# Three residual buffers, layer 1 of a block one stage later, three mixer slots in the dense ring, and casts ahead of other dense slots

**Trace summary.** The page is one execution under the profiler, slowest core; times in us unless marked ns, Lnnn a source line. Parts: engine busy times, 40 slices in busy tenths (PEclk is TensorE's granted clock), DMA queues, the critical chain, the costliest instruction groups (busy, mean ns, idle before and its releaser), DMA issues.

```text
span 2408.1 us, 38385 instructions; the slowest of 8 cores (2361.9 to 2408.1 us)
## 1 busy us (share of the span) xinstructions
PE 1957.3 (81%) x11356; PEld 1030.7 (43%) x11356; DVE 1533.0 (64%) x3139; ACT 990.4 (41%) x1767; POOL 229.2 (10%) x253
## 2 busy tenths in 40 slices
...
GB/s 189 217 148 154 102 108 131 183 113 237 162 166 179 232 201 217 239 189 139 216 217 109 135 164 132 187 243 209 97 227 224 240 197 241 248 204 235 233 239 189
DMA packets 130628, 451.07 MB, mean 187 GB/s; under 512 B 50432, under 2 KB 70016, under 8 KB 83584
## 3 DMA queue, kind: packets, MB, share of 16 engines
...
## 4 chain that ended last, share of the span: by engine, by line
PE 52%; DVE 20%; DMA 13%; issue 9%; ACT 4%; SPq 2%; DVEq 1%; ACTq 0%; POOLq 0%
PE pd L552 20%; PE pd L816 15%; PE pm L619 5%; PE pm L552 4%; DVE FR L1398 3%; DMA wb<-wD 2%; DMA wM<-wb 2%; DMA h<-xT 2%; DMA wD<-wf 2%; DMA wD<-wb 1%; DVE FR L1585 1%; PE pn L564 1%; DVE hnM L1504 1%; DVE tD L1398 1%; SPq L2227 1%
## 5 line engine op out<-in xcount | busy, mean ns | idle before, releaser
L552 PE MATMUL pd<-hnD,wD 128*128 128x512 bf16 (+2 forms) x3040 | 614.7, 357 | 33.0 <-ACT rr L1259 12.6
L816 PE MATMUL pd<-hid,wD 128*128 128x512 bf16 (+2 forms) x2560 | 516.2, 358 | 13.2 <-DMA wD<-wb 6.0
L552 PEld LDWEIGHTS pd<-hnD,wD 128*128 128x128 bf16 x3040 | 297.9, 100 | 309.8 <-issue 98.9
L816 PEld LDWEIGHTS pd<-hid,wD 128*128 128x128 bf16 x2560 | 253.7, 100 | 242.7 <-issue 63.3
L1259 ACT ACTIVATE rr<-pd 128x512 bf16<-128x512 f32 (+2 forms) x320 | 167.3, 531 | 263.9 <-PE pd L552 212.1
L552 PE MATMUL pm<-hnM,wM 128*128 128x512 bf16 (+2 forms) x1120 | 232.6, 363 | 36.9 <-DVE hnM L1504 14.5
L619 PE MATMUL pm<-wM,hnM 128*128 128x512 bf16 x816 | 199.7, 395 | 71.2 <-DMA wM<-wf 48.7
L1398 DVE TENSOR_TENSOR tD<-pd,rsD 128x512 f32<-128x512 f32 (+2 forms) x240 | 146.3, 612 | 139.0 <-PE pd L816 109.8
L1242 ACT ACTIVATE sqD<-h 128x512 bf16<-128x512 f32 (+2 forms) x200 | 113.4, 569 | 272.1 <-DVE h L1402 156.4
L1398 DVE TENSOR_TENSOR hid<-rr 128x512 bf16<-128x512 bf16 (+2 forms) x160 | 67.6, 423 | 175.9 <-ACT rr L1259 175.7
L552 PEld LDWEIGHTS pm<-hnM,wM 128*128 128x128 bf16 x1120 | 111.5, 101 | 148.8 <-issue 62.4
...
## 6 DMA issues: line engine op xcount, KB each, us to landing
...
```

The source lines that it names most:

```text
L552: mm = pe.matmul(ps[0:m, 0:n], w[:, k, o:o + m], src[:, k, so:so + n], start=(k == 0), stop=(k == nk - 1))
L816: mm = pe.matmul(ps[:, 0:n], w[:, k, :], hid[:, k, 0:n], start=(k == 0), stop=(k == 15))
```

**Old kernel.**

- median of 3 runs: 2391.96 us (2390.71 to 2396.93)
- profiled execution: 2409.67 us
- its span on the slowest core: 2408.1 us
- TensorE busy: 1957.3 us (81%)
- VectorE busy: 1533.0 us (64%)
- ScalarE busy: 990.4 us (41%)
- DMA traffic: 451.07 MB, mean 187 GB/s
- cast into wD, wM, wb (software DMA): 32, 13 and 8 of 1024 KB
- mean granted TensorE clock of the slowest core: 0.909

**Reference program.**

```python
def trunk(x, p, pos, ab_state, cd_state, prm):
    ...
    for i in range(DEPTH):
        j = i // 2
        hn = rmsnorm(h, prm['norm_mix'][i])
        if i % 2 == 0:
            out, *st = ab_mixer(hn, pos, conv_s[j], C_s[j], n_s[j], m_s[j], ret_s[j],
            ...
        else:
            out, *st = cd_mixer(hn, lb_all[i], hgrn_s[j], s5r_s[j], s5i_s[j],
            ...
        h = h + out
        hn = rmsnorm(h, prm['norm_ff'][i])
        h = h + jnp.matmul(jnp.square(jax.nn.relu(jnp.matmul(hn, prm['w_ff1'][i]))), prm['w_ff2'][i])
        gate = jax.nn.sigmoid(jnp.matmul(rmsnorm(h, prm['norm_ple'][i]), prm['w_ple_gate'][i]))
        h = h + gate * jnp.matmul(p[i], prm['w_ple_proj'][i])
    y = rmsnorm(h, prm['norm_final'])
```

**Change tried.**

- `FLOW`, one list now for mixer and dense parts, is (0,0), (1,0), (2,0), (0,1), (1,1) and then as before: layer 1 of block 0 comes after layer 0 of block 2.
- h has three buffers, the third of 384 tokens; block 2 has 384 tokens and block 3 has 512. Blocks 0, 2 and 4 load their input once, straight into h; 1 and 3 twice as before.
- Mixer slots 3, 4 and 5 go through the dense ring in block 0. The dense ring's first loads stand at the start.
- The casts straight to `wb` are other twelve dense slots: four behind the first four retention projections of stage 0 (`AHEAD0`), eight behind groups of four feed-forward tiles of the dense part (1,0) (`AHEAD1`), each with a semaphore of its own, and from a lane k of their own.
- The scratch for software DMA is set to 4096.
- The four sequences in `ORDER` for TensorE, ScalarE, VectorE and SyncE, and that of GpSimd, are new throughout; they are left out below, as are the edits that only replace `h[b % 2]` by `h[b % 3]`.

```diff
-SBS = [(0, 512, False), (512, 512, False), (1024, 512, False), (1536, 384, False), (1920, 128, True)]
+SBS = [(0, 512, False), (512, 512, False), (1024, 384, False), (1408, 512, False), (1920, 128, True)]
...
-EARLY = range(RING["D"], RING["D"] + 8)
+AHEAD0 = (('f2', 0, 5), ('f2', 0, 7), ('pg', 0, 0), ('pg', 0, 1))
+AHEAD1 = (('f1', 1, 1), ('f1', 1, 3), ('f2', 1, 1), ('f2', 1, 3), ('f1', 1, 5), ('f1', 1, 7), ('f2', 1, 5), ('f2', 1, 7))
+LENT = (("m", 3), ("m", 4), ("m", 5))
 ENDN = (64, 48, 16)
+FLOW = [(0, 0), (1, 0), (2, 0), (0, 1), (1, 1), (3, 0), (2, 1), (4, 0), (3, 1), (4, 1)]
...
+    for c in range(8):
+        out += [(("rq", b, c), 3.4 * f, (("m", 4 + c // 4),))]
+        if b == 0 and c < len(AHEAD0):
+            out += [(("pc", AHEAD0[c], "rq", b, c), 0.0, ())]
...
+        for j in range(16):
+            out += [(("f1", b, L, hf, j), 2.1 * f, (("f1", L, hf * 4 + j // 4),))]
+            k = 4 * hf + j // 4
+            if (b, L) == (1, 0) and j % 4 == 3 and k < len(AHEAD1):
+                out += [(("pc", AHEAD1[k], "f1", b, L, hf, j), 0.0, ())]
...
-        if b + 2 < NB:
-            out += [(("hx", b + 2), 0.0, ())]
+        if b == 0:
+            out += [(("hx", 3), 0.0, ())]
...
+def ring_of(lane, name, b):
+    return "D" if b == 0 and name in LENT else lane
+def cast_ahead(name, b):
+    return b == 0 and name in AHEAD0 + AHEAD1
+def written(name, b):
+    return b == 0 and name[0] != "s5" and not cast_ahead(name, b)
...
-    order_d = [(0, 0), (1, 0), (0, 1), (2, 0), (1, 1), (3, 0), (2, 1), (4, 0), (3, 1), (4, 1)]
-    order_m = [(0, 0), (1, 0), (0, 1), (2, 0), (1, 1), (3, 0), (2, 1), (4, 0), (3, 1), (4, 1)]
     flat = []
     for ph in range(11):
-        d = dense(*order_d[ph - 1]) if ph > 0 else []
+        d = dense(*FLOW[ph - 1]) if ph > 0 else []
         m = []
         if ph < 10:
-            b, L = order_m[ph]
+            b, L = FLOW[ph]
             m = mixer_a(b) if L == 0 else mixer_c(b)
...
-    for pos, (X, step, used) in enumerate(flat):
+    for pos, (lane, step, used) in enumerate(flat):
         for name in used:
+            X = ring_of(lane, name, step[1])
             k = current.get(name)
             if k is None or step[1] != k[1]:
                 i = len(seq[X])
                 seq[X].append((name, step[1]))
                 current[name] = (i, step[1])
                 begun[(X, i)] = pos
-            last[(X, current[name][0])] = pos
+            last[(ring_of(lane, name, step[1]), current[name][0])] = pos
...
-    steps = [("hx", 0)]
+    steps = []
     steps += [("ld", "M", i) for i in range(RING["M"])]
-    before, early = {}, list(EARLY)
+    steps += [("ld", "D", i) for i in range(RING["D"])]
+    before = {}
     for (X, i), pos in begun.items():
-        if seq[X][i][1] == 0 and seq[X][i][0][0] != "s5" and not (X == "D" and i in EARLY):
+        if written(*seq[X][i]):
...
-            if x[0] == "M" and len(early) > 0:
-                steps += [("pc", early.pop(0)) for _ in range(min(2, len(early)))]
-        if step == ("mp", 0, 7):
-            steps += [("ld", "D", i) for i in range(RING["D"])]
...
-    nc = bass.Bass("TRN2", target_bir_lowering=False)
+    nc = bass.Bass("TRN2", target_bir_lowering=False, dynamic_dma_scratch_size=4096)
...
-        early_cast = [counter("ec%d" % i, 16) for i in range(2)]
-        x_in, hx_in = [counter("x_in%d" % i, 16) for i in range(2)], [counter("hx_in%d" % i, 16) for i in range(2)]
+        early_cast = {name: counter("ec_%s%d%d" % name, 16) for name in AHEAD0 + AHEAD1}
+        x_in, hx_in = [[counter("x_in%d%d" % (i, j), 16) for i in range(2)] for j in range(3)], counter("hx_in", 16)
...
-        h = [sb_("h%d" % i, [128, 8, TM]) for i in range(2)]
+        h = [sb_("h%d" % i, [128, 8, n]) for i, n in enumerate((512, 512, 384))]
...
+        def xin(b):
+            return xf if b in (1, 3) else h[b % 3]
...
-                act.activation(q[:, 0:n], (xf if L == 0 else h[b % 2])[:, c, 0:n], AF.Square).then_inc(*A.up())
+                act.activation(q[:, 0:n], (xin(b) if L == 0 else h[b % 3])[:, c, 0:n], AF.Square).then_inc(*A.up())
...
-                hc = h[b % 2][:, c, 0:n]
+                hc = h[b % 3][:, c, 0:n]
                 if c == 0 and L == 0:
-                    dve.wait_ge(*at("hx", b))
+                    if b in (1, 3):
+                        dve.wait_ge(*at("hx", b))
+                    else:
+                        yield
+                        dve.wait_ge(*at("x", b, 0))
+                        dve.wait_ge(*at("x", b, 1))
...
-                elif b > 1:
-                    yield
-                    sp.wait_ge(*at("Y", b - 2, 3))
-                    sp.wait_ge(*at("ze", b - 2))
+                elif b == 3:
+                    yield
+                    sp.wait_ge(*at("Y", 1, 3))
+                    sp.wait_ge(*at("ze", 1))
+                elif b == 4:
+                    for k in range(4):
+                        yield
+                        sp.wait_ge(*at("y_out", 1, k))
                 for i in range(2):
-                    sp.dma_start(out=xf[:, 4 * i:4 * i + 4, 0:NT], in_=D["xT"][512 * i:512 * i + 512, tok0:tok0 + NT].rearrange("(c p) t -> p c t", p=128)).then_inc(*x_in[i].up())
-                    mark(x_in[i], "x", b, i)
+                    sp.dma_start(out=xin(b)[:, 4 * i:4 * i + 4, 0:NT], in_=D["xT"][512 * i:512 * i + 512, tok0:tok0 + NT].rearrange("(c p) t -> p c t", p=128)).then_inc(*x_in[b % 3][i].up())
+                    mark(x_in[b % 3][i], "x", b, i)
             def hx(b):
                 tok0, NP, has_s, NT = sizes(b)
-                if b == 1:
-                    for k in range(4):
-                        yield
-                        sp.wait_ge(*at("rows", k))
-                elif b > 1:
-                    for k in range(4):
-                        yield
-                        sp.wait_ge(*at("y_out", b - 2, k))
-                sp.dma_start(out=h[b % 2][:, :, 0:NT], in_=D["xT"][:, tok0:tok0 + NT].rearrange("(c p) t -> p c t", p=128)).then_inc(*hx_in[b % 2].up())
-                mark(hx_in[b % 2], "hx", b)
+                for k in range(4):
+                    yield
+                    sp.wait_ge(*(at("rows", k) if b == 1 else at("y_out", 0, k)))
+                sp.dma_start(out=h[b % 3][:, :, 0:NT], in_=D["xT"][:, tok0:tok0 + NT].rearrange("(c p) t -> p c t", p=128)).then_inc(*hx_in.up())
...
-            def pc(i):
-                name, b = seq["D"][i]
+            def pc(name, *pace):
                 n = SLOTS[name]
-                pool.dma_start(out=wb[ROW[name]][:, 0:n], in_=D["wf"][ROW[name]][:, 0:n]).then_inc(*early_cast[i % 2].up())
-                mark(early_cast[i % 2], "wo", "D", i)
+                pool.wait_ge(*at(*pace))
+                pool.dma_start(out=wb[ROW[name]][:, 0:n], in_=D["wf"][ROW[name]][:, 0:n]).then_inc(*early_cast[name].up())
+                mark(early_cast[name], "wo", *where[(name, 0)])
```

More of the change, by code:

```diff
@@ L60 @@
 NWB = len(SLOTS)
-LANES = "DMQHefbc"
+LANES = "DMQHefbck"
 ORDER = {
     "pe":
[L66 to L74, removed]
-    "act":
[L76 to L82, removed]
-    "dve":
[L84 to L91, removed]
@@ new lines @@
+        "97f12k2H213e33b11c123M16Q6M3Q15M5Q2D3QD9M32D2MD2MD3MD39M5QD3Q27D16M5QD3QM5D38M5QD3Q11D21M5QD3Q27D9M5Q3D3Q20D3M6D2M2D7M5Q4MDM5Q2M10DM4D7M5D7M20D6M10D2M"
+        "6D3M3D2M6DM4DM5DM5D5MD7MD4MD8M2D5M4D6M3D3MD2M2D2MD2M5D4M2D2M7DM9D4M6D3M3D3M3DM15D7M7D4M2DM11D6M4DM5D2M10DM19DM8DMD2M2D12M18D4MD2MD4MD4MD2MD4MD2M4D5M7D"
+        "6MD4M4D2M11D2M5DM2D2M3D2M6D4M3D2M3DM5D4M4DM9DM2DM5D3M2DM8D7M2DM5D3M10DM25D6M3D4M7DM11DM5D8MD17MD6MD6M4D5M4D10M4D4M2D2M2D2M16D2M5D3M6D2M6D3M3D2M16D4M19"
+        "D5M4D6M2DM2D3M2D8M5D5MD4M3D7M6D6M2DM21D5MDMD2M2DM2DMDMDM4D3M3DM12DM4D5MD2MD8MD2MD8MD6MD2M3D5M7D6M2D3MD2MD2MD2M17D7M2D4M3D2M2DMD4M6D7M6D4M16DM19D6M6D4M"
@@ new lines @@
+        "8DMDM3D2M3D4M2D2MDM5D2MD7M5DM11D2MD4MD2M2D3MD2M4D6MD2M2D2M2D4M8D2M8D2M2D2M2D3MDMDMD5MDM6D3M4D5M2D3MD4MD3M13D4M4D2M2DMD3M6D9M3DM6D4M2D3MD3M16D7MDMDM10D"
+        "7M26D5M12D3MD3M2D11MD2M4D4MD4MDM3D9M20D4MD5M2D7MDM4D7M2D3M2D2MD2M2D2M5D7M7D4M6DM7D2M4D3M3DM6D7M13D3M6D2M25D6M9D4M12DM13DM10D2M2D6M4D9M20DM4DM2D3M2D5M2"
+        "D4M2DMD3M2D2M4D3MD2M25D7M3DM3DM2DM36D3M10D4M7D2M20D7M4D5MDMD5M5D7M13DMD3M7DM4D6M3D4M4DMDM3D2MD6MD7M2D4MDMDM18D8M3DM6D9M9D8M7DM9D7M2DM14D7M186D",
+    "act":
+        "97f12k2H33b213e11c3MQ2MQ4M2QM3Q2MQ26M2Q4MQ6M2Q6MQ2M2Q3M2Q6M2QM2Q15MQ3M2Q7MQ7M2Q5MQ9M2Q5M4QMQ3M5Q6M2D10MD8M9DM2D3MD16M4QMDMQ10D8M5Q37M5Q19D19M4QMD2MQ3M"
+        "DM5DMD9M4Q3MQ4M5DM4D3M2DM4Q2M2D3M3Q8D2M5DMD2MDM3D5M2D2M5DM10D28M9DMDM2D8MD2M2D2M2D2M2DM5D15MD2MDM2D11MDM7D6M16D2M13D2M8D3M2D24M9DM3D2MDMDM5D6MD3MD2M2D"
+        "2MD3MD2MDM2D2MD3MD3MD6M2DM3D8M2DM2D2M4DM9D4M5D2M15D2M2D29M9DM3D2MDMDM2D10MD3M3D2MD2M2D2MDMDM2D3MD5MDMD4MD2M2D6M4DM6D4M6DM5D4M2D2MD5M2D5MDMDM2DMD2M5D6M"
+        "3DM2DM9D32M9DM2D2M2DMDM3D8M2D2MD2MD2MDM2D10MD2MD3MD9MD3M3D4M5D2M19D2M2D2M4D3MD3MD4M2D4MD3M3D3MDM2D2M2D2M3D6M2D2MD2MD3MD2MD24M11D4M2DM2D3M3D4M2DMDMD4M2"
```

(70 more changed lines are left out.)

14 lines of the change are left out of this document (6 added, 8 removed).

**Predicted.** The prediction took TensorE to bound most of the span, except the first stage, where DMA engines are busy and TensorE does little. Its terms, 30 + 15 + 8 - 10 = 43 us of 2392, gave about 2350 us, range 2305 to 2400.

**Outcome.** Slower: a run takes 1.3% more time than it did.

| | before | after |
|---|---|---|
| median of 4 runs | 2391.34 us | 2425.03 us |
| ratio, 95% interval | | 1.0129 [1.0094, 1.0164] |
| span of the slowest core, profiled execution | 2408.1 us | 2426.8 us |
| spans of all cores | 2361.9 to 2408.1 us | 2390.0 to 2426.8 us |

The change makes the kernel 1.3% slower, about 31 us.

What follows compares the result with a forecast made beforehand.

Steps and rivals of the forecast that it cites:

- the gains of the first stage: Mixer of block 0 alone, to about 245 us: 30 us of cast waits and 15 us of chain pieces counted as saved.
- Waits for casts of mixer slots in the first stage: First stage: three mixer slots find empty dense buffers at once, saving 30 of TensorE's 48.2 us of cast waits.
- The SyncE queue and the table store: First stage's chain: a table store holding SyncE's queue 25.49 us and one landing in 15.96 us; 15 of 41 us saved.
- The end of the second stage: Weight store and block 1 residual on the chain: fewer second x loads and layer 1 moved later save 8 us.
- Four fewer dense slots ready when block 0 reaches its dense layer: Block 0's dense layer: four fewer slots are ready and their casts come through the ring, costing about 10 us.
- The strongest way to the other side: Block 0's dense slots, second and fifth stage: smaller scratch delays some 32 ring casts 2 us each, 2410 us; slower chance 0.13.
- Moving 128 tokens between blocks: Blocks 2 and 3: moving 128 tokens from block 2 to block 3 changes no total.

**Why the prediction was wrong.**

The prediction was 2350 us, a gain of 43 us. Measured was a ratio of 1.0129 [1.0094, 1.0164] to the kernel before, a loss of about 31 us (the medians are 2425.03 and 2391.34 us). Two steps failed: the gains of the first stage were added up as if they reached the end, and the cost of the casts ahead where they were put was no term at all.

**The main cause.** The eight casts of later dense slots, which the change issues as whole-row transfers from one table in DRAM to the other during the dense part of block 1, go out in packets of 32 KB that hold a DMA engine for a median of 4.5 us each. The loads of the dense ring pass the same engines in packets of 8 KB (0.31 us). Where four casts follow each other in 25.5 us, a load issued among them takes 41.1 us instead of 6.0, and TensorE stands still on all eight cores for 14.4 to 21.7 us near 780 to 811 us. Beside the first four it stands still for 6.0 to 14.6 us. All casts ahead, in the same order, cut into packets of 4 KB bring the kernel from a ratio of 1.0129 to 1.0030 [1.0011, 1.0049]. At both places no wait of 4 us or more is then left, but for one of 4.7 us on one core. Another stop, of 9.1 us in the mean, comes up between 741 and 765 us, for a load issued before the next cast ahead. Issuing the last four further apart, in their long packets, brings the ratio to 1.0062 [1.0034, 1.0091], and the stop near 780 us is gone. TensorE's waits for loads of the dense ring from 620 to 900 us, in the mean of the eight cores, go with it: 2.2 us before, 28.9 after, 13.4 with short packets, 9.9 with the last four spread. So cutting the packets alone takes away about three quarters of the loss. The volume has a share that can't be split off: in short packets the casts still hold 46% of the engines' time near 780 us, and a load there still takes up to 25.5 us.

**The second cause.** On TensorE, ScalarE and VectorE the new order puts the dense part of block 0 and the mixer of block 1 in long runs, one after the other. With the same turns dealt finely among each other, that dense part ends 8 us earlier (618 instead of 626 us). Alone this moves the ratio only to 1.0103 [1.0062, 1.0145], an interval that overlaps the one without it; together with the last four casts spread it takes the ratio to 0.9987 [0.9962, 1.0012], clear of the 1.0062 [1.0034, 1.0091] of spread casts alone. No run has the dealt turns together with short packets.

**Point by point.**

- *Waits for casts of mixer slots in the first stage, 30 us to be saved.* The mechanism was right. On core 1 TensorE waited 41.3 us for `wM<-wf` before 270 us, the largest of its waits there; in the kernel after this wait (41.3 us, where 30 was counted) is not among the seven largest (all for VectorE, 27.9 us and less), and casts into the mixer ring land after 19.3 us instead of 26.5. The last gate transposes of the first mixer end at 231 us instead of 270 in the median of the eight cores, 39 us earlier (43 on core 1).
- *The SyncE queue and the table store, 15 us of 41.* The two pieces of the chain, 25.49 and 15.96 us, are 11.03 and 15.49 us on the slowest core after, 15 us less (a further SyncE piece of 4.00 us stands between them). This was right in size as well, but it is part of the same 39 us.
- *The step that failed: those gains were added up as if they reached the end.* TensorE's queue is in a fixed order, and after the shorter mixer part the new order has the norm, the gates and four projections of the mixer of block 1 ahead of the first dense tile. That tile came at 264 instead of 272 us in the median, 8 us earlier, not 39. Of the freed time 11 us of TensorE's work and 18 us of VectorE's had been done ahead by 240 us. From 235 to 310 us TensorE waits for VectorE on core 1 for 14.5, 9.1 and 8.8 us. TensorE's waits in the whole program on core 1, before, then after:

```profile
PE pm L721 <- DVE g L1398: 57.6, 7, 14.6
PE pm L619 <- DMA wM<-wf: 41.3, 3, 25.2
PE pn L564 <- ACT sqD L1242: 40.8, 23, 7.2
PE pm L552 <- DVE hnM L1504: 31.9, 7, 13.4
```

```profile
PE pn L565 <- ACT sqD L1243: 51.2, 31, 5.6
PE pm L553 <- DVE hnM L1505: 43.3, 7, 14.5
PE pm L754 <- DVE ze L1909: 29.3, 10, 5.3
PE pm L722 <- DVE g L1399: 27.8, 6, 12.9
PE pd L817 <- DMA wD<-wb: 25.6, 2, 19.5
```

  The DMA wait has left the list and the wait for the gates (`g`) has halved; waits for the squares (`sqD`), the norm (`hnM`) and `ze` have grown by 10 to 11 us each. That the gain went there is read from these traces. No run isolates it. What is shown is that with the turns dealt finely and the last four casts spread the kernel equals the one before (0.9987), so no gain of 43 us stands behind these two causes.
- *The end of the second stage, 8 us.* The stages now hold other parts, so the term can't be measured by itself. The residual load on the chain was 27.58 us long before and is 14.03 us after, at 628.65 us on the slowest core. That half is as expected, but TensorE did no more work by 620 us (387.1 us on core 1, 389.0 before).
- *Four fewer dense slots ready when block 0 reaches its dense layer, a cost of 10 us.* Wrong in kind: on core 1, from 260 to 625 us, the largest waits of TensorE are for VectorE (17.9, 10.1 and 8.8 us), and none of the seven largest is for a cast into the ring; those casts land after 11.2 us instead of 14.6. The casts ahead were counted here only by what they no longer did in the first stage. What eight of them do where they were put was no term of the sum, and that is the second step that failed: its cost is the main cause, 26.7 us more of waits for the dense ring from 620 to 900 us.
- *The strongest way to the other side: the smaller scratch for software DMA lets casts follow one another with gaps, 2410 us.* The sign came true by another mechanism. The scratch of 4096 alone in the kernel before took 2387.44 us against 2386.51 in its one execution, with landings no longer than before (casts into the dense ring 13.3 us, 14.6 before).
- *Moving 128 tokens between blocks: nothing.* TensorE's busy time is 1959.1 us against 1957.3. No run moved them alone.

The granted clock is no cause of its own: its mean is 0.916 on the slowest core, 0.909 before. In the stop near 780 us it fell from 1.00 to 0.50 (1.2 GHz) on core 1, from 792.5 to 813.0 us. Only the last 3.3 us of that fall on work, so it costs some 2 us at most, an estimate.
